# Sums of squares three blocks ahead from the token layout, and a new load order, in an eight-core hybrid S5 and attention layer

### Which function is being tuned?

```python
y = xf * lax.rsqrt(jnp.mean(xf * xf, axis=-1, keepdims=True) + RMS_EPS)   # per token, over 1024
z = _rmsnorm(h, norm_g[l]) @ w_in[l]
u, g_ssm, q, k, v, g_attn = jnp.split(z, SPLITS, axis=-1)                  # u is 512 wide
# S5: s_t = A s_{t-1} + B u_t, associative scan over all earlier positions
```

### What does the change do?

The token sums of blocks 0 and 1 now come from the token layout too: `tree`, `rms` and `mean` are gone, `square(0)` and `square(1)` stay for the energies. `norm` and `power` run three blocks ahead and, from b = 3 on, between the two `move_u` of an iteration. TensorE spreads the energy of block b + 2 where it did, except that block 2's stands after tile 2 and block 3's after tile 3. `spread_r` and `xs` stand behind the iteration's other pairs. The load queue gets tok 0 and 1 ahead of x 2, then `bc` and `cst` at once, and the angle rows at b = 1, 2, 4, 5, behind token blocks. In the start, `hi(0)` stands ahead of the last four instead of the last two weight rows of ScalarE, and `lo(0)` behind all weight rows of VectorE.

```diff
-BY_TREE = 2
-            normed_in = {b: [b + 2] for b in range(10)} | {10: [12, 13], 11: [14], 12: [15], 13: []}
+            norms_behind_hi = {1: [3], 2: [4]}
+            norms_behind_move = {0: [1, 2], 2: [5]} | {b: [b + 3] for b in range(3, 13)}
+            toks_loaded_in = {0: [2], 1: [3, 4], 2: [5, 6]} | {b: [b + 4] for b in range(3, 12)}
+            guards_in = {1: [2]} | {b: [b + 2] for b in range(2, 11)}
+            spread_in = {10: [13], 11: [14], 12: [15]}
             rounded_in = {b: [b + 1] for b in range(12)} | {12: [13, 14], 13: [15]}
+            theta_in = {1: 0, 2: 1, 4: 2, 5: 3}
...
                 def load_tok(b):
-                    if b >= BY_TREE + 2:
-                        sp.wait_ge(norm_ready, b - BY_TREE - 1)
+                    if b >= 2:
+                        sp.wait_ge(norm_ready, b - 1)
...
                 load_x(0)
                 load_x(1)
+                load_tok(0)
+                load_tok(1)
                 load_x(2)
-                load_tok(2)
+                sp.dma_start(self.bc[:, :, :, :], i["bc"]).then_inc(bc_loaded, 16)
+                sp.dma_start(self.cst[:, TOP:], i["cst"][:, TOP:]).then_inc(bc_loaded, 16)
                 for b in range(PAST):
                     if b + 3 < BLOCKS:
                         load_x(b + 3)
-                        load_tok(b + 3)
...
+                    for n in toks_loaded_in.get(b, []):
+                        load_tok(n)
...
-                    if 1 <= b < 5:
-                        n = b - 1
+                    if b in theta_in:
+                        n = theta_in[b]
...
                 square(0)
-                self.piece_hi(act, 0, range(2, 6))
+                self.piece_hi(act, 0, range(2, 4))
                 hi(0)
-                self.piece_hi(act, 0, range(6, KT))
+                self.piece_hi(act, 0, range(4, KT))
                 square(1)
+                norm(0)
                 for b in range(PAST):
                     for n in rounded_in[b]:
                         hi(n)
-                    if b > 0:
-                        for n in normed_in[b]:
-                            norm(n)
+                    for n in norms_behind_hi.get(b, []):
+                        norm(n)
                     if 3 <= b < 7:
                         trig_p(b - 3)
                     if b == 7:
                         trig_e()
                     move_u(2 * b)
+                    for n in norms_behind_move.get(b, []):
+                        norm(n)
                     if b == 0:
-                        norm(2)
                         trig_base()
                     move_u(2 * b + 1)
...
                 g.wait_ge(cst_loaded, 16)
-                tree(0)
-                tree(1)
                 power(0)
-                power(1)
                 for b in range(PAST):
-                    for n in normed_in[b]:
+                    for n in norms_behind_hi.get(b, []) + norms_behind_move.get(b, []):
                         power(n)
...
                         tile(2 * b)
                         if b == 0:
                             spread_block_energy(1)
-                            rms(0)
                             tile(1)
-                            rms(1)
+                        else:
                             spread_block_energy(2)
-                        else:
-                            spread_block_energy(3)
                             pe.wait_ge(theta_ready, 1)
...
                             tile(3)
+                            spread_block_energy(3)
                         continue
                     tile(2 * b)
-                    for n in normed_in[b]:
-                        if n < FOLDED:
-                            spread_block_energy(n)
+                    for n in guards_in.get(b, []):
+                        spread_block_energy(n)
...
                     tile(2 * b + 1)
-                    for n in normed_in[b]:
-                        if n >= FOLDED:
-                            spread_r(n)
                     for n in pairs[1:]:
                         pair(n, 0)
+                    for n in spread_in.get(b, []):
+                        spread_r(n)
```

More of the change, by code:

```diff
@@ L302, in past @@
             pw_a, pw_b = (scratch(STEP // 2 * GROUPS).rearrange("p (l g) -> p l g", g=GROUPS) for _ in range(2))
-            sq = [free[:, n * KT * BT:(n + 1) * KT * BT].rearrange("p (k t) -> p k t", k=KT) for n in range(BY_TREE)]
+            sq = [free[:, n * KT * BT:(n + 1) * KT * BT].rearrange("p (k t) -> p k t", k=KT) for n in range(2)]
             taken[0] = 0
@@ L411, in norm @@
                 def norm(b):
-                    act.wait_ge(tok_loaded[b % 2], 16 * (b // 2))
+                    act.wait_ge(tok_loaded[b % 2], 16 * (b // 2 + 1))
                     for n in range(BT // P):
@@ L511, in _ @@
                     out=o, in0=a, scalar=x, in1=b, op0=op0, op1=op1))
[L513 to L516, removed]
                 def guard_of(b):
@@ L535, in xs @@
                 def xs(b):
+                    v.wait_ge(x_loaded[b % 3], 16 * (b // 3 + 1))
                     v.wait_ge(r_done, b - FOLDED + 1)
@@ L701, in _ @@
                 guard_of(0)
-                for k in range(2, 6):
+                for k in range(2, KT):
                     self.piece_lo_row(v, 0, k)
                 lo(0)
-                for k in range(6, KT):
-                    self.piece_lo_row(v, 0, k)
                 guard_of(1)
-                mean(0)
                 unscale_of(0)
                 for b in range(PAST):
+                    if b == 1:
+                        guard_of(2)
+                        unscale_of(2)
                     for n in rounded_in[b]:
@@ L714, in _ @@
                     if b == 0:
-                        mean(1)
                         unscale_of(1)
@@ L721, in _ @@
                         pair_state(pairs[0], 0, self.q_sum)
[L722 to L723 removed]
+                    if b > 1:
+                        for n in guards_in.get(b, []):
                             guard_of(n)
                             unscale_of(n)
[L726 to L727 removed]
                     for n in pairs[1:]:
                         pair_state(n, 0, self.q_sum)
+                    for n in spread_in.get(b, []):
+                        xs(n)
                     if b == 0:
@@ L733, in _ @@
                         rows_out_of_psum()
+                        guard_of(3)
+                        unscale_of(3)
                         step_powers()
@@ L763, in _ @@
             def _(g):
[L764 to L769, removed]
-                def power(b):
[L773 to L781, removed]
+                def power(b):
+                    g.wait_ge(norm_ready, b + 1)
+                    if 2 <= b < FOLDED:
+                        nc.gpsimd.tensor_tensor(energy[:, b:b + 1], token_ms[:, b, 0:1], token_ms[:, b, 1:2], ADD).then_inc(
+                            energy_ready, 1)
+                    adding.link(nc.gpsimd.tensor_scalar(rstd[:, b, :], token_ms[:, b, :], 1.0 / D / X_SCALE ** 2,
+                                                        EPS / X_SCALE ** 2, MUL, ADD))
                     nc.gpsimd.tensor_tensor(rstd[:, b, :], rstd[:, b, :], self.minus_half.to_broadcast([P, BT // P]),
@@ L847, in _ @@
                 w_hi, w_lo = self.piece(0)[1:]
-                def rms(b):
-                    pe.wait_ge(summed, b + 1)
-                    if b > 0:
-                        pe.wait_ge(mean_ready, b)
-                    for n in range(BT // P):
-                        last = nc.tensor.matmul(r_ps[:, b, n:n + 1], sq[b][:, 0, n * P:(n + 1) * P],
-                                                self.cst[:, ONES:ONES + 1], start=True, stop=True)
-                    last.then_inc(rms_done, 1)
                 def spread_block_energy(b):
```

7 lines of the change are left out of this document (1 added, 6 removed).

### What does the profiler show before the change?

The page is one execution under the profiler, slowest core; times in us unless marked ns, Lnnn a source line. Parts: engine busy times, 40 slices in busy tenths (PEclk is TensorE's granted clock), DMA queues, the critical chain, the costliest instruction groups (busy, mean ns, idle before and its releaser), DMA issues. The chain is left out here.

```text
span 523.4 us, 5963 instructions; the slowest of 8 cores (509.8 to 523.4 us)
## 1 busy us (share of the span) xinstructions
PE 439.4 (84%) x2123; PEld 238.9 (46%) x2123; DVE 345.4 (66%) x593; ACT 254.0 (49%) x409; POOL 168.3 (32%) x176
## 2 busy tenths in 40 slices
PE   0196997979979998999856899989998996299995
PEld 0143443434534554466422348565666672254442
DVE  0657547778965878556957739688597940858552
ACT  3665478788535451121324543543533669297321
POOL 0342034623154346257669930036000022300010
PEclk9999998999989999888767688888999858699999
DMA  8867867784583352000076036125052344400052
GB/s 218 277 201 225 228 215 207 191 280 125 158 262 83 103 162 80 0 22 20 20 216 99 29 42 158 54 34 139 0 137 45 61 120 160 162 1 1 0 162 80
DMA packets 25045, 62.54 MB, mean 120 GB/s; under 512 B 14248, under 2 KB 16104, under 8 KB 19496
## 3 DMA queue, kind: packets, MB, share of 16 engines
q1 hardware_dynamic: 25016, 62.17, 42.6%
HBM read 56.10 MB, written 4.61 MB: 116 GB/s over the span
## 5 line engine op out<-in xcount | busy, mean ns | idle before, releaser
L891 PE MATMUL past_acc<-all_weights,past_ring_hi 128*128 128x512 f16 x448 | 137.9, 394 | 8.0 <-ACT past_ring_hi L425 6.8
L1246 PE MATMUL own_acc<-all_weights 128*128 128x512 f16 x312 | 84.1, 436 | 6.0 <-PEq L269 5.4
L891 PE MATMUL past_acc<-all_weights,past_ring_lo 128*128 128x512 f16 x224 | 85.7, 388 | 0.0
L891 PEld LDWEIGHTS past_acc<-all_weights,past_ring_hi 128*128 128x128 f16 x448 | 45.0, 102 | 61.2 <-issue 9.9
L1246 PEld LDWEIGHTS own_acc<-all_weights 128*128 128x128 f16 x312 | 33.9, 111 | 52.1 <-issue 41.8
L249 ACT ACTIVATE all_weights<-all_weights,all_gain_scaled 128x256 f16<-128x256 f32 (+1 forms) x64 | 31.6, 528 | 53.4 <-DVE all_top L237 31.3
L257 DVE SCALAR_TENSOR_TENSOR all_weights<-all_weights,all_gain_scaled 128x256 f16<-128x256 f32 (+1 forms) x64 | 48.9, 809 | 9.2 <-ACT all_weights L249 9.1
L440 ACT ACTIVATE past_u<-past_acc,past_unscale 128x512 f32<-128x512 f32 x26 | 17.6, 680 | 57.6 <-PE past_acc L891 57.6
L820 POOL TENSOR_TENSOR past_spun<-past_spun 128x448 f32<-128x448 f32 (+2 forms) x24 | 25.3, 1056 | 40.4 <-DVE past_spun L680 39.1
L891 PEld LDWEIGHTS past_acc<-all_weights,past_ring_lo 128*128 128x128 f16 x224 | 22.4, 100 | 28.1 <-issue 3.6
L901 PE MATMUL past_v_ps<-past_u,past_powers 128*128 128x224 f32 x128 | 33.0, 400 | 2.1 <-DVE past_spun L680 1.5
(11 more groups left out here) (288 smaller groups left out, 804.4 us busy)
## 6 DMA issues: line engine op xcount, KB each, us to landing
past_tok<-in_x_tok SPq DMA_DIRECT2D x14, 1024.0 KB, 10.0
past_raw_two<-in_x_t SPq DMA_DIRECT2D x11, 1024.0 KB, 7.5
all_weights<-in_w SPq DMA_DIRECT2D x9, 1024.0 KB, 6.7
all_weights<-in_x_t SPq DMA_DIRECT2D x5, 1024.0 KB, 9.4
past_u<-rows SPq DMA_DIRECT2D x4, 768.0 KB, 6.6
all_weights<-in_w_out SPq DMA_DIRECT2D x1, 2560.0 KB, 11.7
own_cos<-in_x_own SPq DMA_DIRECT2D x4, 512.0 KB, 9.6
out<-own_sin SPq DMA_DIRECT2D x8, 256.0 KB, 2.3
```

Source lines behind the costliest of these rows:

```text
L891: last = nc.tensor.matmul(acc[:, t % 2, :], x[:, b % 2, k, at], w[:, k, :], start=m == 0, stop=m == len(steps) - 1)
L1246: last = nc.tensor.matmul(out, w[:, k, c0:c0 + P], x[:, k, :], start=m == 0, stop=m == last_step)
```

### How long did it take before?

| | us |
|---|---|
| median of 3 runs | 520.89 (519.69 to 558.0) |
| profiled execution | 525.58, of it span 523.4 on core 6 |
| cores of that execution | 509.8 to 523.4 |
| stage `past()` | 0 to 268.7 |

### What was predicted before the run?

TensorE in past(), running tile after tile except for waits, was taken as the bound. Savings 4.6 + 13.7 + 5.0 + 2.2, less 6.0 and 1.0, give 18.5 us: 520.9 to 502.4 us, range 497 to 514.

### Did it help?

Faster: a run takes 3.4% less time than it did.

The changed kernel takes 504.43 us (median, 498.37 to 506.37) where the kernel before, measured beside it, takes 520.43: a ratio of 0.9655 [0.9594, 0.9717], 3.4% faster. The forecast was 502.4 us, within 497 to 514. A few runs of every kernel were disturbed (one of 558.0, for instance); the ratios leave them out, the medians don't.

What follows compares the result with a forecast made beforehand.

Steps and rivals of the forecast that it cites:

- The start: Before tile 2: without trees and with hi(0) sooner, tile 2 starts at 37.0 instead of 41.58, 4.6 us saved.
- The energy waits: TensorE's remaining seven waits for GpSimd's energy go, 13.7 us saved; clock drops with three of them, 5.0 us.
- The diagonal: TensorE's wait for block 15's diagonal goes: spread_r(15) behind the pairs, token sums no later; 2.2 us saved.
- What comes back: New waits in the past loop from later token loads and a full ScalarE: together 6.0 us lost.
- Tile 3: Late tok 2 holds norm(2), then trig_base and move_u(1) on ScalarE: 1.7 us of waiting before tile 3.
- Spreads of blocks 3 and 4: Energy spreads still right behind their norm: 0.7 us lost for both.
- Tiles 7 and 8: Late norm(5) holds move_u(5), 0.3 us at tile 7; hi(4) and trig_p(0) ahead of move_u(6), 2.3 us.
- "It fits": ScalarE after move_u(6): 10.4 us of work in a block in which TensorE has 10.7.
- Tile 16: trig_e waits for VectorE's tile angles, so tile 16 waits 2.2 us instead of 1.22: 1.0 more.
- The angle rows: Third and fourth angle rows, loaded behind token loads, may be late and hold trig_p and move_u(2b): 1.0 us lost.
- Rival B: The 0.81 clock comes earlier in the loop: 511 if from 160, 530 if from 74; chance 0.12.
- Rival A: The waits move to ScalarE and the loads and eat about half of what is saved: 511; chance 0.19.

Runs made afterwards that it cites:

- runs 2 and 3: Run 2: kernel before with only the change's start order, ratio 1.0023. Run 3: changed kernel with the old start order, ratio 0.9674.
- run 4: Changed kernel with spread_r and xs ahead of the iteration's other pairs again: median 516.54 us (508.56 to 536.49).
- run 8: Changed kernel with GpSimd's discrete_b and tile_factors in iteration 2 instead of 4 and 3: 499.43 us, ratio 0.957.
- run 5: Changed kernel with the third and fourth load of angle rows one iteration sooner (b = 3 and 4): 504.74 us.
- best3: Changed kernel with discrete_b and tile_factors in iteration 2, trig_e behind move_u(14) and norm(10), more_powers in iteration 9: 501.31 us, ratio 0.9529.

### Why was the prediction right, and where its sum was not?

**The start, 4.6 forecast, 4.1 measured.** TensorE began at 24.1 (23.4 forecast) and tile 2 at 37.5 (37.0). As argued, VectorE's weight rows take 0.74 us each without the trees (2.96 for four) where they took 1.22. On the median core tile 2 came 5.0 us sooner. But of the order's part nothing can be seen at the end (runs 2 and 3).

**The energy waits, 13.7 and 5.0.** Right that a block of look-ahead removes them: behind 60 us there is none, and the drops of the earlier trace rows at 50, 85 and 150 are gone on core 6. Wrong was that no wait at the energy spread would be over 1 us: every core has one of 2.3 to 2.4 at block 4's. And the order of work on ScalarE and GpSimd was not the whole cause of the stands before, as the rows on GpSimd below show.

**The diagonal, 2.2.** Right in size and in the cause named first, the place (run 4).

**What comes back: 6.0 forecast, 14.0 measured** (15.2 less the 1.2 that stood there before). This is the step that was mis-sized. By piece, on core 6:

- Tile 3: 0.4 ahead of the transposes and 1.0 ahead of the tile, forecast 1.7. `norm(2)` began at 40.24, behind its load, as said.
- Spreads of blocks 3 and 4: 3.6, forecast 0.7. Tok 3 came late too, `norm(3)` waited for it until 49.18. For block 4 the cause is on GpSimd. The timelines of ScalarE, VectorE and GpSimd, core 6:

```profile
49.18 1.06 ACT L419 ACTIVATE past_tok<-past_tok 128x1024 f32<-128x1024 f32 x1 [2.39 <-DMA past_tok<-in_x_tok]
```

```profile
57.24 2.35 DVE L544 SCALAR_TENSOR_TENSOR past_ring_lo<-past_raw_two,past_guard,past_ring_hi 128x2048 f16<-128x2048 f32 x1
```

```profile
51.44 0.19 POOL L770 TENSOR_TENSOR past_energy<-past_token_ms 128x1 f32<-128x1 f32 x1 [7.67 <-ACT past_tok L419]
57.30 2.35 POOL L770 TENSOR_TENSOR past_energy<-past_token_ms 128x1 f32<-128x1 f32 x1 [4.62 <-ACT past_tok L419]
```

An add of one element per partition takes 0.19 us, but 2.35 when it starts just behind a `lo`, which takes 2.35. The Trainium skill (SBUF — State Buffer, Who interferes with whom) says that a VectorE instruction with two inputs in SBUF and a GpSimd instruction that reads SBUF share a port which the first one keeps to its end. This trace agrees, here and in run 8, to 0.2 us.

The kernel before paid this price too. Timelines of VectorE and GpSimd in it, core 6:

```profile
85.06 2.35 DVE L543 SCALAR_TENSOR_TENSOR past_ring_lo<-all_weights,past_guard,past_ring_hi 128x2048 f16<-128x2048 f32 x1
```

```profile
85.54 1.92 POOL L778 TENSOR_TENSOR past_energy<-past_token_ms 128x1 f32<-128x1 f32 x1 [7.50 <-ACT past_tok L415]
```

TensorE's stand that ends at 87.51 waited for this add, and the one that ends at 113.72 for another of 1.91 us. So some 3.4 of the 13.7 us were adds that stood behind a `lo`, and neither ScalarE's order nor GpSimd's own list, which the prediction gave as reasons. With the look-ahead TensorE no longer stands for either.

- Tiles 7 and 8: 1.5, all at tile 8 (77.26), forecast 0.3 + 2.3.
- Tiles 10, 12 and 14: 0.7, 1.9 and 1.1, forecast nothing. "It fits" had counted ScalarE alone; VectorE, slowed by GpSimd's `tile_factors` and `discrete_b`, was late (run 8).
- Tile 16: 2.1 more, forecast 1.0. VectorE's tile angles again: ScalarE waited 2.53 for them ahead of `trig_e`.
- The clock drop behind it: 1.7, forecast nothing. The wait was priced at its length, although had just shown what stands of 3 us cost beside it.

**The angle rows, 1.0 forecast, nothing measured** (run 5).

**Rival B, the lower clock sooner, did not come in this execution.** The loop ran 72 us without a wait at 1.00, on all eight cores. It went the other way: cores 6 and 7, alone at 0.81 from about 209 before, ran at full clock until about 245 after. That accounts for much of why core 6's span fell by 26.9 us, while the loop gave 13.4. Why those two cores were slowed before, no run here tells. But it did come in the second execution of the same kernel (`after_again`), which took 502.84 us. Windows of its core 6:

```profile
68.00:76.00 8.00, 8.00 (x33) 3.29 (x32) 5.17 (x13) 7.94 (x12) 2.69 (x4) 0.82 0.84 293
88.00:96.00 8.00, 8.00 (x34) 3.56 (x33) 7.93 (x5) 6.38 (x10) 7.69 (x5) 0.82 0.48 185
```

Core 7 had the same, cores 0 to 3 were at 1.00 there. The prediction had named 0.81 before 190 as a sign that it is wrong. Here it cost some 3.1 us of clock and yet nothing at the end: core 6 waited less than any other and started the move of tile 27 first, at 197.86. One argument for this rival was misread as well: TensorE had gone 34 us without a wait of 3 us between 50.2 and 84.5 already, and longer behind 87.5, at full clock.

**The sum.** On core 6 the loop gave 13.4 instead of 18.5: start -0.5, what came back -8.0, the rows +1.0, the lower clock that the loop no longer met +1.6, and 0.8 that no row names. **Rival A**, half of the gain eaten, was the nearer description: 14.0 of the 22.5 us taken away behind the start came back. The forecast of the total stood, 2.0 us off, because its range left room and because errors offset each other, which is luck in part: the rows, the lower clock and the unnamed rest made up for 3.4 us of what came back. On the median core the loop's end came 14.4 us and the own stage 14.6 us sooner; the other 1.4 of the 16.0 lie behind that and are not explained.

**The signs.** Tile 27 was to be done near 196 and was at 199 to 205, depending on the core. The waits for `move_u` were to stand near 44, 74 and 119 and nowhere else; they stand at 45, 77 and 127, and at 89 and 113 as well. The own stage was to start at 248 to 250 and did at 250.4. Tile 27 could be late and the own stage nearly on time because the stretch between, 52 us in the forecast as on core 6 before (51.1), took 47.4 when that core kept its clock.

### What carries over to other kernels?

When an edit takes a wait off the critical engine, price what stands next in the queues of the engines that now have to keep up, all of them: here 14 of 22 us came back, from VectorE and GpSimd as well as from the fuller ScalarE. A new stand of 3 us costs its clock drop too, as the old ones did. Large two-operand work on GpSimd belongs where VectorE has little to do: moving two calls by one or two iterations took away two waits, 2.5 to 3.0 us together, on every core, and 2.0 to 3.5 us at the own stage. And a wait whose data are late only moves when its first reader is put later, so the producer has to come forward as well. The price of what comes back differs from core to core and from execution to execution, so read it on more than one.

### What was not expected of the hardware?

- GpSimd's add of 128 x 1 took 0.19 us alone, 1.92 when it began 0.5 us into a `lo` of 2.35 and 2.35 when it began 0.1 us into one. VectorE's 128 x 512 operation of 0.75 took 1.43 and 2.10 behind GpSimd's of 128 x 512 and 128 x 896, and its one-input operation of 0.43 took 1.84 behind another of these (at 83.48, core 6). What was new was the price, one instruction of the other engine each time, for work as small as one element.
- The same stand before tile 5 was followed by different clocks on different cores of one execution: on core 5 (first line; 2.28 us of waiting) 0.59 for the next four microseconds, on core 6 (second line; 2.28 too) 1.00. A clock drop can be forecast from a stand's length only as likely.

```profile
60.00:64.00 4.00, 3.81 (x12) 1.53 (x13) 3.20 (x11) 0.00 (x0) 1.01 (x3) 0.59 0.93 276
60.00:64.00 4.00, 4.00 (x20) 1.80 (x20) 3.56 (x11) 0.00 (x0) 0.69 (x1) 1.00 0.98 289
```

- The lower clock of 0.81 met two cores of a die in the loop's last part before and none there after, although the loop after is denser. Where it came in the loop of other executions, it came to a pair of cores at the same time: cores 6 and 7 of `after_again` as shown, and in `best3` cores 4 and 5 from 104 to 112 us (0.86 and 0.85 on the mean).
